# A dense FFN whose loops over the eleven groups are written out on all four engines

## What was changed

A helper `groups` takes the place of `Fori` in the four wide functions. Where `sw.ahead` is 4, which is the dense FFN alone, it calls the body once for each group with the group's number as a constant, so the code is straight; elsewhere the hardware loop stays. The loader's `Swi` is given the same `ahead` of 4, which it did not need before. Order, buffers and waits of the work are as before.

```diff
+        def groups(eng, sw, first, one):
+
+            if sw.ahead == 4:
+                for g in range(first, sw.G):
+                    one(g)
+            else:
+                with eng.Fori(first, sw.G) as g:
+                    one(g)
+
         def swi_pe(eng, sw, N, next_block=lambda sw: None):
...
             gate_up(0, sw.unit0, True)
-            with eng.Fori(1, sw.G) as g:
+
+            def one(g):
                 gate_up(g, lambda j: sw.unit(g, j), False)
                 down(g - 1, lambda j: sw.unit(g, j))
+            groups(eng, sw, 1, one)
             next_block(sw)
             down(sw.G - 1, lambda j: sw.last(j - 4))
...
# swi_act, and in the same way swi_dve
             body(1, True)
-            with eng.Fori(2, sw.G) as g:
-                body(g, False)
+            groups(eng, sw, 2, lambda g: body(g, False))
...
# swi_load
-            gu(sw.unit0, 0)
-            with eng.Fori(1, sw.G) as g:
+            def one(g):
                 gu(lambda j: sw.unit(g, j), g)
                 dn_(lambda j: sw.unit(g, j), g - 1)
+            gu(sw.unit0, 0)
+            groups(eng, sw, 1, one)
             dn_(lambda j: sw.last(j - 4), sw.G - 1)
...
                 if l == 0:
-                    swi_load(sp, 0, Swi(SWI_BASE[0], FFN_G, 0, 0))
+                    swi_load(sp, 0, Swi(SWI_BASE[0], FFN_G, 0, 0, 0, 4))
```

## The computation

```python
D_MODEL, SEQ, D_FF = 1024, 512, 2816

def _swiglu(x, wg, wu, wd):
    return (jax.nn.silu(x @ wg) * (x @ wu)) @ wd

x = _layer_norm(ALPHA * x + (1.0 + gate1) * y, ln1_g[layer], ln1_b[layer])
h = x * (1.0 + scale2) + shift2
if layer % 2 == 0:
    y = _swiglu(h, ffn_w_gate[j], ffn_w_up[j], ffn_w_down[j])
else:
    y = _moe_swiglu(h, router_w[j], exp_w_gate[j], exp_w_up[j], exp_w_down[j])
```

## The kernel as it stood

| what | value |
|---|---|
| time, median of 3 runs | 2943.84 us (2941.63 to 2947.88) |
| the profiled execution's own time | 2955.28 us |
| its span in the profile | 2953.3 us |
| instructions in the profile | 42195 |
| TensorE matmul busy | 2498.4 us (85%) |
| VectorE busy | 1720.2 us (58%) |
| ScalarE busy | 1224.7 us (41%) |
| GpSimd busy | 263.5 us (9%) |
| mean granted TensorE clock | 0.918 |

### One profiled run, no edit

How to read it: one execution, slowest core, us unless ns; L and a number is a source line. 1 busy time by engine, 2 the same in 40 slices (tenths; PEclk the granted TensorE clock), 3 DMA queues, 4 the chain that set the end, 5 groups by cost and what they waited for, 6 DMA issues and landing times. The chain is left out here.

```text
span 2953.3 us, 42195 instructions
## 1 busy us (share of the span) xinstructions
PE 2498.4 (85%) x14338; PEld 2210.1 (75%) x14339; DVE 1720.2 (58%) x2090; ACT 1224.7 (41%) x1783; POOL 263.5 (9%) x256
## 2 busy tenths in 40 slices
PE   5878789999868787688989889958999997989892
PEld 4766667777747666487878779947888886979791
DVE  6544556644475444687777745533444446868686
ACT  2234432222122353366767644413222215757672
POOL 1130028300011310000000000000000000000004
PEclk9978899999989798799999989979999998999996
DMA  7646025433146210089898846622232325979793
GB/s 284 213 137 235 15 64 177 127 95 93 58 135 195 73 43 29 15 284 314 298 313 301 305 137 204 193 84 86 95 112 92 114 71 198 359 254 358 260 359 128
DMA packets 342900, 509.84 MB, mean 173 GB/s; under 512 B 17516, under 2 KB 272594, under 8 KB 342736
## 3 DMA queue, kind: packets, MB, share of 16 engines
q1 hardware_dynamic: 325936, 448.47, 45.5%
q0 software_dynamic: 15136, 53.27, 5.7%
q10 hardware_dynamic: 1664, 6.29, 0.5%
HBM read 480.71 MB, written 25.17 MB: 171 GB/s over the span
## 5 line engine op out<-in xcount | busy, mean ns | idle before, releaser
L205 DVE TENSOR_TENSOR WL<-RAW,WH 128x1024 fp32r<-128x1024 f32 (+1 forms) x802 | 976.9, 1260 | 547.0 <-ACT WH L199 541.8
L199 ACT CAST WH<-RAW 128x1024 fp32r<-128x1024 f32 (+1 forms) x802 | 808.3, 1048 | 500.3 <-PE PS L754 321.9
L754 PE MATMUL PS<-HTH,WH 128*128 128x448 f32 (+2 forms) x1248 | 429.0, 344 | 28.6 <-PE PS L772 16.7
L754 PE MATMUL PS<-HTH,WL 128*128 128x448 f32 (+2 forms) x1248 | 426.2, 342 | 0.0
L754 PE MATMUL PS<-HTL,WH 128*128 128x448 f32 (+2 forms) x1248 | 426.1, 341 | 0.0
L920 PE MATMUL PS<-WH,HTH 128*128 128x256 f32 x1344 | 391.1, 291 | 0.1
L920 PE MATMUL PS<-WL,HTH 128*128 128x256 f32 x1344 | 384.3, 286 | 0.0
L920 PE MATMUL PS<-WH,HTL 128*128 128x256 f32 x1344 | 384.3, 286 | 0.0
L754 PEld LDWEIGHTS PS<-HTH,WH 128*128 128x128 f32 x1248 | 238.1, 191 | 58.0 <-issue 31.1
L920 PEld LDWEIGHTS PS<-WL,HTH 128*128 128x128 f32 x1344 | 262.0, 195 | 3.8
L920 PEld LDWEIGHTS PS<-WH,HTH 128*128 128x128 f32 x1344 | 261.9, 195 | 3.7 <-DVE WL L205 0.3
(11 more groups left out here) (255 smaller groups left out, 3754.7 us busy)
## 6 DMA issues: line engine op xcount, KB each, us to landing
RAW<-in_exp_w_gate SPq DMA_DIRECT2D x224, 512.0 KB, 5.4
RAW<-in_exp_w_up SPq DMA_DIRECT2D x224, 512.0 KB, 5.9
RAW<-in_exp_w_down SPq DMA_DIRECT2D x224, 512.0 KB, 4.6
MODW<-in_w_mod POOLq DMA_DIRECT2D x80, 512.0 KB, 4.2
RAW<-in_w_in SPq DMA_DIRECT2D x32, 512.0 KB, 4.8
expert_rows<-ZERO SPq DMA_DIRECT2D x4, 4096.0 KB, 27.9
RAW<-in_ffn_w_gate SPq DMA_DIRECT2D x22, 512.0 KB, 3.8
RAW<-in_ffn_w_up SPq DMA_DIRECT2D x22, 512.0 KB, 3.8
```

What stands on the lines that cost most here:

```text
L199: eng.copy(WH[s][:, 0:n], RAW[s][:, 0:n]).then_inc(rounded, 1)
L205: eng.tensor_tensor(WL[s][:, 0:n], RAW[s][:, 0:n], WH[s][:, 0:n].bitcast(fp32), SUB).then_inc(split, 1)
L754: ins = eng.matmul(PS[:, 2 * w + fc, 0:N], wt[s][:, o:o + P], xt[:, k, 0:N], start=(k == 0 and j == 0), stop=(k == DC - 1 and j == 2))
```

## Expected

TensorE was taken to bound the dense FFN, so only gaps in its stream count. Nine turns at 0.45 us give 4.1 us, plus perhaps 0.5 from the first matmul: 2943.8 - 4.5 = 2939.3 us, range 2931 to 2948.

## Measured

The edit hardly moved the run time (-0.26%).

| | before | after |
|---|---|---|
| time, median of 14 runs | 2943.35 us (2936.40 to 2951.87) | 2935.69 us (2930.86 to 2942.33) |
| ratio, with its 95% interval | | 0.9974 (0.9963 to 0.9985) |
| the profiled execution's own time | 2955.28 us | 2934.51 us |
| its span | 2953.3 us | 2932.6 us |

The written-out kernel is 7.7 us or 0.26% faster; its interval runs from 4.4 to 10.9 us (0.0015 and 0.0037 times 2943.35). The spans of the two profiled executions lie 20.7 us apart, much more than the medians, so they must not be subtracted; stretches of the two traces can be compared. One of the 32 executions of the kernel before that runs 1 to 4 are compared with took 5029.9 us, in a slow state; it is left out, so that kernel's median is 2944.29 us there. The ratios are estimated from all the other executions, so they can differ a little from the quotient of two medians.

A forecast was written before the change was run, and what follows sets the result against it.

The forecast's parts named there:

- the gap at each of nine turns: Dense FFN, last down to next gate matmul: 1.15 us instead of 0.23, with TensorE idle for 0.75 us.
- a wait which stays: At each group's end TensorE waits for its own last partial product; in straight code this takes 0.70 us, 0.30 idle.
- a jump, with its register work, which goes: At each turn of TensorE's dense FFN loop: removing it saves about 0.45 us, nine times 4.1 us.
- What bounds the stage: Dense FFN: TensorE is busy 33.25 of 34.00 us; shorter loops on the other three engines buy nothing.
- The 0.70 us that the prediction read from straight code in the kernel before: Behind the last group's down pass, the next instruction starts 0.70 us after the last matmul, with 0.30 us idle.
- The extra 0.5 us from the first matmul: First matmul after each turn takes 0.49 instead of 0.39 us; writing out perhaps saves 0.5 us more in all.
- A slower kernel: Whole kernel slower by over 0.2%; chance 0.16.
- a time within 0.2% of the kernel before: Whole kernel's time changes by no more than 0.2%, as the forecast gain of 0.15% would; chance 0.50.
- one that is faster by more: Whole kernel faster by over 0.2%; chance 0.34.

The follow-up runs named there:

- runs 1 to 4: From the kernel before: TensorE's loop alone written out, 0.9986; the other three alone, 1.0006; two groups per TensorE turn, 0.9993; loops kept, TensorE's wait removed, 0.9955.

## Afterwards

### Why the prediction was right, and what its sum left over

The prediction said that TensorE sets the pace in the dense FFN, that only the gap at each of nine turns counts, and that this gap consists of a wait which stays and a jump, with its register work, which goes. It forecast 2939.3 us (a gain of 4.5 us), with a range of 2931 to 2948; measured were 2935.69 us and a ratio of 0.9974 (0.9963 to 0.9985). The mechanism came as it said, but the median fell by more than its sum, and that surplus did not repeat.

- **What bounds the stage: right.** With TensorE's loop alone written out a group fell from 34.02 to 33.55 us, as in the full change, and the kernel took 2939.68 us (0.9986 of the kernel before). With the other three loops alone written out a group stayed at 34.00 to 34.04 us and the kernel at 2945.48 us (1.0006).
- **The main cause of the gain: the jump of TensorE's loop behind an empty queue, shown.** At the end of each group TensorE waits for its own last product and has nothing queued. In the loop the step, the jump and a move then follow (36, 207 and 37 ns) before the next matmul can be queued; straight code has none of them, and the turn falls from 1.15 to 0.70 us, nine times. With two groups to each turn of the loop the four turns that jump kept 1.15 to 1.18 us and the five without a jump took 0.77 or 0.78: 0.37 us is the jump with its step, 0.08 us register arithmetic.
- **That the wait is what exposes it: shown.** With the loop kept and the wait taken away (the next group's first matmul gives the slot free instead), the same 208 ns jump ran 4.1 us ahead of its matmul, all turns fell to 0.23 us, and the kernel took 2930.22 us (0.9955): a larger gain than that of the full change. The Trainium skill, "Perfetto Trace Analysis", section Sequencer Loop, says that a sequencer pushes engine instructions into a queue and executes control instructions itself; the trace agrees, with the jump at 599.7 us and the matmul behind it at 603.79.
- **The 0.70 us that the prediction read from straight code in the kernel before: right.** The turn behind the last group, already straight before, took 0.70 us, and so did all nine turns after the change.
- **The extra 0.5 us from the first matmul: missed.** The prediction thought that its 0.49 us might fall to 0.39 in each turn and counted 0.5 us for it in all. It fell to 0.47, which is 0.2 us in nine turns; only without the wait was it 0.39. So the nine groups give 9 x 0.475 = 4.3 us in the trace, and the whole FFN went from 384.7 to 385.2 us down to 379.8 to 380.9 us, three profiles of each kind.
- **A slower kernel, to which the prediction gave 0.16: did not occur.** The longer code had to be fetched, and TensorE's instruction queue moved 1.10 MB instead of 0.93, but no turn after the change was longer than 0.70 us.
- **The size: 4.3 us are accounted for, 7.7 were measured first.** The first interval begins at 4.4 us. The same kernel measured again gained 3.8 us between the medians and 5.3 by the ratio (0.9982, 0.9968 to 0.9996), and TensorE's loop alone written out 4.6 and 4.1 (0.9986). Stages that the change doesn't touch differ by 4.5 and 5.8 us between two profiles of the unchanged kernel. So the excess is most likely noise, which is argued and not shown: a further gain of a microsecond or two can't be excluded. The prediction gave 0.50 to a time within 0.2% of the kernel before and 0.34 to one that is faster by more; the first measurement fell on the second (0.26%), and the repeat just inside the first (0.18%).

### What to carry to other kernels

In this kernel a hardware loop on TensorE cost nothing where its queue still held work (a turn of 0.23 us), and 0.45 us a turn where the engine waits for itself at the end of the body (1.15 us against 0.70): look for the idle time at the turn, and for a place in straight code that has the same wait, and price the jump by their difference. Where the wait can go, take the wait away and keep the loop: here that gave 1.04 us a group instead of 0.475, with short code. Writing out the loops of the three engines that are not the bottleneck gave nothing (1.0006, 0.9994 to 1.0018).

A gain of 0.15% is near what 14 executions can resolve: two measurements of one kernel gave 0.9974 and 0.9982. The length of the stage in the traces told the kernels apart, where the times alone did not.

### What the runs showed of the hardware that was not expected

The taken jump is dear on TensorE's sequencer and cheaper on VectorE's. In the kernel before, within the FFN, TensorE's nine taken jumps and the one that falls through at the end:

```profile
L793 PEldq COMPARE_BRANCH  x9: 207/208/222, 479.2 to 751.4; - x9
```

```profile
L793 PEldq COMPARE_BRANCH  x1: 76/76/76, 785.5 to 785.5; - x1
```

and VectorE's, eight taken (56 ns each) and the last one falling through (50 ns):

```profile
L877 DVEq COMPARE_BRANCH  x9: 50/56/56, 484.0 to 756.2; - x9
```

Here a taken jump is 208 ns on TensorE and 56 on VectorE. The Trainium skill, "Advanced Engine Details and Errata", section Control Flow Timing, gives about 108 ns for a compare-and-branch; this trace has 208 ns taken and 76 ns not taken on TensorE, and the measurement decides. The experts' narrow loop runs the same dear jump and hides it: it starts at 1295.8 us,

```profile
L948 PEldq COMPARE_BRANCH  x1: 208/208/208, 1295.8 to 1295.8; - x1
```

and the first matmul behind it starts at 1297.45 us without a gap, and nothing in that loop makes TensorE wait for itself:

```profile
1296.99 0.62 PE L938 MATMUL PS<-WH,HAL 128*128 128x512 f32 x2
1297.45 0.28 PE L920 MATMUL PS<-WH,HTH 128*128 128x256 f32 x1
```
